# Pool branch by source tile with early loads, paired attention scores, and the final norm moved beside the last expert pair

## The diff under test

It edits three places. (1) Pool: its loads, one bias table and the cached keys and values are issued in the projection block; products go by source tile, with a band 144 columns wide that also holds the neighbours' share, summed into PSUM banks that zero products open; two groups sit in the two 64-row halves of a bank, and `w_pool` is multiplied from both halves. (2) Attention: queries are no longer zero-padded; units are ordered in pairs of heads, and the pair's score products use rows 0 to 63 and 64 to 127 of PE; a pair uses PSUM banks 0 to 3. (3) Experts: in the last pair both gate/up products come first, then `down_rest`, then both down products; sums of all tokens up to the pair before are loaded, normalised and stored meanwhile; the last pair's rows are added, gathered, normalised and scattered to `y_all` by index.

```diff
+    # projection block, SP
+    sp.wait_ge(proj_evac, last_of[5] + 1)
+    sp.wait_ge(shifted, len(by_block))
+    load_table(sp, 0)
+    sp.dma_start(winmask, k_winmask).then_inc(att_in, 16)
     ...
+    sp.wait_ge(proj_mm, last_of[6] + 1)
+    sp.dma_start(band, k_band).then_inc(pool_in, 16)
+    sp.dma_start(ck, cache_k).then_inc(att_in, 16)
+    sp.dma_start(cv, cache_v).then_inc(att_in, 16)
     # pool block, PE
-    for n, (s, b) in enumerate(terms):
-        last = nc.tensor.matmul(bank(t % 2)[0:PD, g * P:(g + 1) * P], pin[:, s, g * PD:(g + 1) * PD],
-                                band[:, g * 6 + b, :], start=(n == 0), stop=(n == len(terms) - 1))
+    for s in range(NT):
+        if s == 0:
+            pe.wait_ge(zeroed, 1)
+            for n in ZEROED:
+                nc.tensor.matmul(bank(n), ident, zeros, start=True, stop=False)
+        for a, b, at, kind in span_of(s):
+            for g in range(PG):
+                row = PD * (g % 2)
+                col = 3 * (g // 2) * BANK
+                last = nc.tensor.matmul(ps[row:row + PD, col + a:col + b], pin[:, s, g * PD:(g + 1) * PD], band[:, g * 4 + kind, at:at + b - a],
     ...
+def span_of(s):
+    if s == CTX_TILE:
+        return [(LAT, TOK, HALO, 3)]
+    lo, hi = max(0, s * P - HALO), min(LAT, (s + 1) * P + HALO)
+    kind = 1 if s == 0 else 2 if s == CTX_TILE - 1 else 0
+    cuts = [lo] + [c for c in range(BANK, LAT, BANK) if lo < c < hi] + [hi]
+    return [(a, b, a - s * P + HALO, kind) for a, b in zip(cuts, cuts[1:])]
     # attention block, PE
-    if i >= 2:
-        pe.wait_ge(s_read, i - 1)
-    q = qaT[:, h, t * P:(t + 1) * P]
-    base = 2 * (i % 2)
+def score(p):
+    if p:
+        pe.wait_ge(s_read, 2 * p)
+    pair = [(HD * n, 2 * n) + att[2 * p + n] for n in range(2)]
     ...
+    for row, base, h, t, r0, _, _ in pair:
+        nc.tensor.matmul(bank(base), qaT[row:row + HD, h // 2, t * P:(t + 1) * P],
+                         kaT[row:row + HD, h // 2, r0 * GRID_W:r0 * GRID_W + BANK], start=True, stop=True)
     ...
+    for p in range(len(att) // 2):
+        if p + 1 < len(att) // 2:
+            score(p + 1)
+        turn(2 * p)
+        if p:
+            weigh(2 * p - 1)
+        turn(2 * p + 1)
+        weigh(2 * p)
     # expert block, SP, PE and POOL
+def final(turn):
+    for t in range(NT):
+        sp.dma_start(z[t], moe_sum[t * P:(t + 1) * P, :]).then_inc(sums_in[t // 3], 16)
+    for t in range(NT):
+        sp.wait_ge(z_out, NT * turn + t + 1)
+        sp.dma_start(y_all[t * P:(t + 1) * P, :], z[t]).then_inc(y_stored, 16)
+    sp.wait_ge(y_stored, 16 * NT * (turn + 1))
     ...
+    used = over_count(pe)
+    down(NE - 2)
+    down(NE - 1)
     ...
+    add_rows(3 * PAIRS - 3)
+    add_rows(3 * PAIRS - 2)
+    pool.wait_ge(x_turned, 3 * PAIRS)
+    pool.wait_ge(y_added, 16 * ADDS)
+    for n, q in enumerate(range(3 * PAIRS - 3, 3 * PAIRS)):
+        pool.indirect_dma_start(xs[n], None, moe_sum, bass.IndirectOffsetOnAxis(row_ids[:, y_list(q):y_list(q) + 1], 0)).then_inc(last_in[n], 16)
+    pool.wait_ge(y_stored, 16 * NT)
+    for n, q in enumerate(range(3 * PAIRS - 3, 3 * PAIRS)):
+        pool.wait_ge(l_out, n + 1)
+        if n:
+            pool.wait_ge(last_stored, 16 * n)
+        pool.indirect_dma_start(y_all, bass.IndirectOffsetOnAxis(row_ids[:, y_list(q):y_list(q) + 1], 0), xs[n], None).then_inc(last_stored, 16)
     # expert block, DVE, last pair
+    silu(NE - 2)
+    silu(NE - 1)
+    batch(0, 0)
+    outputs(3 * PAIRS - 3)
+    batch(1, 0)
+    outputs(3 * PAIRS - 2)
+    batch(2, 0)
+    outputs(3 * PAIRS - 1)
+    dve.wait_ge(last_in[2], 16)
+    v.tensor_tensor(xs[2], xs[2], yo[1], ALU.add).then_inc(l_sum, 1)
+    for n in range(3):
+        finish(n)
+def batch(b, turn):
+    c = slice(3 * b, 3 * b + 3)
+    dve.wait_ge(z_sq, NT * turn + 3 * b + 3)
+    v.tensor_scalar(fs[:, 0, c], fs[:, 0, c], 1.0 / D, EPS, ALU.mult, ALU.add).then_inc(z_mean, 1)
+    dve.wait_ge(z_guess, ZS * turn + b + 1)
+    newton(st, fs[:, 2, c], fs[:, 3, c], fs[:, 0, c])
+    for t in range(3 * b, 3 * b + 3):
+        v.scalar_tensor_tensor(out=z[t], in0=z[t], scalar=fs[:, 2, t:t + 1], in1=fn, op0=ALU.mult, op1=ALU.mult).then_inc(z_out, 1)
```

More of the change, by code:

```diff
@@ L53 @@
 WINDOWS = (2, 4, 8, 16)
+HALO = max(WINDOWS) // 2
+WIDE = P + 2 * HALO
 N_GATES = 16
@@ L391, in program @@
         after_mlstm_in = ar.at
-        qaT, kaT = ar.take([HEADS, TOK]), ar.take([3, TOK])
+        qaT, kaT = ar.take([3, TOK]), ar.take([3, TOK + P])
         va = ar.take([NT, AW])
@@ L440, in sums_after, with place, load_table @@
             return parts_after(i - 2)
+        late = after_proj + len(wring) * KD * AW
+        end_free = SB_COLUMNS - NT * MW
+        HALF_RING = KD * AW
+        def place(at, shape):
+            return Arena(sb, SB_COLUMNS).put(at).take(shape)
+        band = place(after_proj, [PG * 4, WIDE])
+        pr = [place(after_proj + n * SW_, [SW_]) for n in range(2)]
+        pt = [place(after_proj + n, [SW_ // P, P]) for n in (2 * SW_, HALF_RING + TAB_SLOTS * GRID_W)]
+        ck, cv = (place(after_proj + 3 * SW_ + n * AW, [AW]) for n in range(2))
+        pT = place(after_proj + HALF_RING, [2, TOK])
+        kc_nat = place(after_proj + HALF_RING + 2 * TOK, [AW])
+        stat = place(after_proj + HALF_RING + 2 * TOK + AW, [HEADS * NT, 4])
+        winmask = place(late, [TAB_SLOTS, GRID_W])
+        wp = place(late + TAB_SLOTS * GRID_W, [2, PD])
+        ps_row = place(late + TAB_SLOTS * GRID_W + 2 * PD, [PW])
+        tab1_at = late + TAB_SLOTS * GRID_W + 2 * PD + PW
+        tab = [place(n, [TAB_SLOTS, GRID_W]) for n in (end_free - TAB_SLOTS * GRID_W, tab1_at, tab1_at + TAB_SLOTS * GRID_W, after_proj + HALF_RING)]
+        BIAS_AT = late + D + MW + 12 + 2 * BANK
+        assert 2 * PG * 2 * WIDE <= 3 * SW_ and 3 * SW_ + 2 * AW <= HALF_RING and tab1_at <= BIAS_AT
+        assert 2 * TOK + AW + HEADS * NT * 4 <= HALF_RING and TAB_SLOTS * GRID_W + SW_ <= 2 * TOK
+        assert tab1_at + 2 * TAB_SLOTS * GRID_W <= end_free - TAB_SLOTS * GRID_W >= ar.at
+        att_in, tab_in = sem("att_in"), [sem(f"tab_in{n}") for n in range(4)]
+        pool_in, rpb_spread = sem("pool_in"), sem("rpb_spread")
+        def load_table(sp, h):
+            for half in range(2):
+                for s0, n, dr in ((0, EDGE_SLOTS, 1 - half), (EDGE_SLOTS, INNER_ROWS, 3 - half)):
+                    src = bass.AP(rpb_rows.tensor, (h * RPB_R + dr) * GRID_W * PADW + GRID_W - 1,
+                                  [[PADW - 1, GRID_W], [GRID_W * PADW, n], [1, GRID_W]])
+                    sp.dma_start(tab[h % 4][GRID_W * half:GRID_W * (half + 1), s0:s0 + n, :], src).then_inc(tab_in[h % 4], 16)
         assert last_of[3] > EVERY * REST + 2 and CCP_AT + KD * 32 <= after_mlstm_in - 2 * NT * 64
@@ L561, in _ @@
                             scale = float(MD) ** -0.5 if c0 == C_QB else 1.0
[L562 to L568, removed]
+                        if groups[g][0] == "T":
+                            dst = qaT if c0 == C_QA else kaT
+                            ins = nc.vector.tensor_scalar(dst[:, b, t0:t0 + tn], p[:, 0:tn], bias, scale, ALU.add, ALU.mult)
                         else:
@@ L620, in program @@
         ar.at = after_proj
[L623 to L645, removed]
@@ L660, in _ @@
             def _(sp):
[L661 to L667, removed]
+                sp.dma_start(out_v, va[:, CTX_TILE, :]).then_inc(out_stored, 16)
+                for h in (1, 2):
+                    load_table(sp, h)
             @block.gpsimd
@@ L671, in _ @@
                 nc.clear_and_free_semaphores(first_sems)
+                pool.wait_ge(att_in, 48)
+                for h in range(2):
+                    pool.wait_ge(tab_in[h], 64)
+                    masked(h)
             @block.tensor
             def _(pe):
[L675 to L679, removed]
[L680 to L694 removed]
@@ new lines, in _ @@
+                pe.wait_ge(att_in, 48)
+                for j in range(3):
+                    nc.tensor.transpose(bank(6)[:, j * P:(j + 1) * P], ck[:, j * P:(j + 1) * P], ident)
+                for j in range(3):
+                    last = nc.tensor.transpose(bank(7)[:, j * P:(j + 1) * P], kaT[:, j, LAT:TOK], ident)
+                last.then_inc(ck_turned, 1)
+                pe.wait_ge(pool_in, 64)
+                for s in range(NT):
[4 more added lines that the diff above has]
+                    for a, b, at, kind in span_of(s):
+                        for g in range(PG):
+                            row = PD * (g % 2)
+                            col = 3 * (g // 2) * BANK
+                            last = nc.tensor.matmul(ps[row:row + PD, col + a:col + b], pin[:, s, g * PD:(g + 1) * PD], band[:, g * 4 + kind, at:at + b - a],
+                                                    start=(s == CTX_TILE), stop=(s, b) in ((4, BANK), (7, LAT), (8, TOK)))
+                    if s in (4, 7, 8):
+                        last.then_inc(pool_mm, 1)
@@ new lines, in _ @@
```

(175 more changed lines are left out.)

197 lines of the change are left out of this document (94 added, 103 removed).

## The program it belongs to

```python
def neighborhood_attention(q, k, v, ck, cv, rpb):      # 6 heads of 64
    # each latent token sees 8 grid rows of keys, plus 128 cached keys
    s_loc = einsum(q, k_window) * scale + bias(rpb)    # masked outside 16 columns
    s_ctx = einsum(q, ck) * scale
    p = softmax(concat([s_loc, s_ctx], -1))
    return p_loc @ v_window + p_ctx @ cv

def multiscale_pool(u, w_pool, pool_scale):            # 4 groups of 64, windows 2/4/8/16
    outs = [mean(u[g], window g, centred, clipped) - u[g] for g in range(4)]
    return einsum('btgc,gce->btge', stack(outs), w_pool) * pool_scale

def trunk_layer(...):
    ...
    mixed = concatenate([out_a, out_b, out_c], -1) @ w_out
    x = x + g1 * mixed
    h2 = rms_norm(x, norm2) * (1 + sc2) + sh2
    x = x + g2 * grouped_moe(h2)                       # 16 experts, top 2 of one group
    return x

y = rms_norm(x, final_norm)
```

## The kernel as it stood

| what | us |
|---|---|
| time, median of 3 runs (1579.41 to 1583.56) | 1582.14 |
| the profiled execution's own time | 1586.08 |
| its span in the trace | 1584.4 |
| PE busy in the span | 1398.8 (88%) |
| pool stage, 443.0 to 488.5: PE busy | 33.67 of 45.50 |
| attention, 488.5 to 646.0: PE / DVE / ACT busy | 152.24 / 98.64 / 74.97 of 157.50 |
| last expert pair, 1472 to 1534: PE busy | 61.99 of 62.00 |
| after the last product, 1534 to 1584.4: PE busy | 0.00 of 50.40 |

### One profiled run, no edit

The page is one execution under the profiler, slowest core; times in us unless marked ns, Lnnn a source line. Parts: engine busy times, 40 slices in busy tenths (PEclk is TensorE's granted clock), DMA queues, the critical chain, the costliest instruction groups (busy, mean ns, idle before and its releaser), DMA issues. The chain is left out here.

```text
span 1584.4 us, 16826 instructions
## 1 busy us (share of the span) xinstructions
PE 1398.8 (88%) x6802; PEld 989.6 (62%) x6802; DVE 531.2 (34%) x1249; ACT 293.7 (19%) x642; POOL 180.6 (11%) x134
## 2 busy tenths in 40 slices
PE   3899999999979999767599994799999999999970
PEld 2445445545767888647545553787797877977840
DVE  2321451111104666668733335322212122122113
ACT  5200000221003444423511111110100000001003
POOL 0200000000001100054000000412112021120110
PEclk9999999999989999879799996699999999999985
DMA  9695321010031320001152266259677596785526
GB/s 338 223 190 182 113 93 41 0 40 29 0 95 32 40 36 7 21 11 62 35 197 80 80 225 239 80 147 308 197 265 256 194 305 200 240 278 193 174 29 243
DMA packets 121610, 218.64 MB, mean 138 GB/s; under 512 B 40805, under 2 KB 50789, under 8 KB 121383
## 3 DMA queue, kind: packets, MB, share of 16 engines
q1 hardware_dynamic: 108475, 184.26, 35.9%
q0 software_dynamic: 9808, 33.20, 8.1%
q10 hardware_dynamic: 3248, 0.08, 0.1%
HBM read 186.89 MB, written 33.70 MB: 139 GB/s over the span
## 5 line engine op out<-in xcount | busy, mean ns | idle before, releaser
L1581 PEld LDWEIGHTS ps<-sb 128*128 128x128 f32 x2048 | 334.5, 191 | 6.2 <-issue 6.2
L1581 PE MATMUL ps<-sb 128*128 128x192 f32 x2048 | 338.1, 328 | 0.0
L498 PE MATMUL ps<-sb 128*128 128x512 f32 (+1 forms) x576 | 191.8, 494 | 3.7 <-PEq L229 3.7
L501 PE MATMUL ps<-sb 128*128 128x384 f32 (+1 forms) x576 | 175.0, 464 | 0.0
L498 PEld LDWEIGHTS ps<-sb 128*128 128x128 f32 x576 | 95.5, 193 | 102.2 <-issue 98.5
L501 PEld LDWEIGHTS ps<-sb 128*128 128x128 f32 x576 | 108.5, 190 | 67.0 <-DVE sb L577 2.6
L1512 PE MATMUL ps<-sb 128*128 128x512 f32 x288 | 134.2, 622 | 0.0
L1898 DVE TENSOR_TENSOR sb<-ps,sb 128x192 f32<-128x192 f32 x64 | 22.9, 358 | 295.2 <-ACT sb L1704 295.2
L1597 PE MATMUL ps<-sb 128*128 128x512 f32 x256 | 112.5, 592 | 0.0
L1447 POOL DMA_INDIRECT moe_sum<-sb x32 | 56.2, 1755 | 426.8 <-DVE sb L1916 350.6
L1512 PEld LDWEIGHTS ps<-sb 128*128 128x128 f32 x288 | 56.7, 202 | 65.7 <-issue 65.7
(11 more groups left out here) (295 smaller groups left out, 1476.7 us busy)
## 6 DMA issues: line engine op xcount, KB each, us to landing
sb<-in_w_gate SPq DMA_DIRECT2D x16, 2048.0 KB, 8.5
sb<-in_w_up SPq DMA_DIRECT2D x16, 2048.0 KB, 13.8
sb<-in_w_down SPq DMA_DIRECT2D x32, 1024.0 KB, 10.8
sb<-in_w_ada SPq DMA_DIRECT2D x12, 2048.0 KB, 18.3
sb<-in_w_in SPq DMA_DIRECT2D x7, 1536.0 KB, 7.2
sb<-in_x_all SPq DMA_DIRECT2D x18, 512.0 KB, 7.1
h_rows<-sb POOLq DMA_DIRECT2D x12, 512.0 KB, 6.1
moe_sum<-sb SPq DMA_DIRECT2D x9, 512.0 KB, 2.6
```

Of the source, the lines that this page charges most:

```text
L498: last = nc.tensor.matmul(bank(i % U_BANKS)[0:m, 0:tn], w[:, k, b * m:(b + 1) * m], hT[:, k, t0:t0 + tn], start=(k == 0), stop=(k == KD - 1))
L501: last = nc.tensor.matmul(bank(i % U_BANKS)[:, 0:m], hT[:, k, t0:t0 + P], w[:, k, 0:m], start=(k == 0), stop=(k == KD - 1))
L1581: last = nc.tensor.matmul(bank(f % 2)[:, n * CAP:(n + 1) * CAP], gate_w(w_of[odd], n, k, f), xT[:, k, odd * CAP:(odd + 1) * CAP], start=(k ...
```

## On the chip

Change in run time: -3.1%.

The changed kernel takes 1532.46 us (median of 4 runs, 1527.02 to 1534.17), beside 1580.99 us for the kernel before on the same chip: a ratio of 0.9686, 95% interval 0.9655 to 0.9716, or 48.5 us less. The profiled execution took 1534.17 us, its span 1532.5 us.

| stretch | before, us | after, us | saved |
|---|---|---|---|
| start to the end of the projection | 443.4 | 442.3 | 1.1 |
| end of the projection to the first score | 45.1 | 17.5 | 27.6 |
| first score to the end of attention | 157.1 | 143.8 | 13.3 |
| end of attention to the last product | 888.4 | 888.8 | -0.4 |
| last product to the end | 50.4 | 40.1 | 10.3 |

The account below looks back on a forecast made before the run. The prediction took PE, or what PE waits for, to bound all three places; savings of 21 (pool), 24 (attention) and 17 us (tail) sum to 62 us, giving 1521 us, range 1500 to 1545.

Parts of the forecast that it names:

- Pool stage: Projection's end to first score: about 24 us instead of 45, 21 saved, by earlier loads and fewer instructions.
- a wait of 10 us: Between projection and first score: 10 of 45 us wait for loads; issued under the projection, that wait goes.
- the products: Pool: 168 of 272 instructions remain at about 0.12 us each; zero products and transposes add 4 us.
- the expert rest: Experts: column halves seem to overlap, 32 instructions of 512 columns in 7.1 us, where 16 full ones take 7.0.
- Attention: Attention: overlapping 64-row score products of two heads save 26 us in all; with some DVE waits, 24 counted.
- a pair costs what one unit cost: Attention scores: if heads overlap, 0.65 us saved on 24 ten-row units, about 0.45 on 24 eight-row ones.
- The rival of the forecast: Attention: no row-half overlap, pairs wait for DVE, 127 us; about 1670 us in all; slower had chance 0.03.
- Tail: After the last product: 50 us without PE work; loads, norms and stores move under the pair, 17 saved.
- what stays: Tail: last indexed adds, three gathers, a norm and three serial scatters of about 5 us each, roughly 33 us.

## Review

### Why the prediction was right in its direction and range, and where its terms were off

The forecast was 1521 us with a range of 1500 to 1545; measured were 1532.46 us. It summed three savings, 21 + 24 + 17 = 62 us, where 48.5 were gained (51.9 between the two profiled executions, to which the stretches below belong). **The main cause of the gain is what was forecast: three stretches in series, each limited by PE or by what PE waits for, became shorter: from the projection's end to the first score 45.1 to 17.5 us, attention 157.1 to 143.8 us, from the last product to the end 50.4 to 40.1 us.** With experts and final norm put back the kernel took 1541.42 us, so the last stretch is worth 9.0 us and the first two 41.0 of the 1582.43 us that the kernel before took beside it; nothing between attention and the last product moved by more than half a microsecond. That the total came within 11.5 us of the forecast is in part luck: the pool stage saved 6.6 us more than its term, which hid part of the 17.4 us by which the other two fell short.

*Pool stage (forecast 21 saved, measured 27.6).* Taking the loads forward was forecast to remove a wait of 10 us. With the loads put back to the start of the pool stage the kernel took 1545.09 us, 12.6 us more, and PE waited 15.2 us. The mis-sized term is the products: 168 of 272 instructions were to remain, at about 0.12 us each, as before. (The traces have 160 of 256, and 8 zero products, which changes that term by 1 us.) Measured were 0.055 us for the 88 band instructions (4.94 us), because the groups alternate between the two 64-column halves of PE's array and overlap; with one half's products all ahead of the other's the same 88 took 9.27 us. The prediction saw this overlap for attention and for the expert rest, and did not apply it here. The 72 instructions behind them, which use the two halves of PE's rows, took 6.5 us, 0.09 us each; no run takes that part by itself.

*Attention (forecast 24 saved, measured 13.3).* The mechanism was right: score products of two heads in the two halves of PE's rows overlap. The scores of two units that see ten grid rows of keys took 1.49 us where they had taken 2.62; when both heads were made to use rows 0 to 63, so that the odd head scores with the even head's queries and keys, four 512-column instructions took 3.58 us instead of 1.87 at the same clock. The Trainium skill, page "TensorEngine Tiling (Array Packing)", section "Tiling Modes", says that tiles of the array work independently, with loads and products of different tiles in parallel, each tied to its own partitions. The traces agree in both directions, 1.8 times for row halves and 1.9 for column halves.

Two sizes were off, and these are the terms that failed here. First, the step "a pair costs what one unit cost" holds to 1.49 us against 1.31, and transposes and gaps grew a little: a ten-row pair comes every 5.56 us against 6.5, 0.94 saved where 1.3 were forecast. In the undisturbed last third of attention the scores of the context tile, the last of each pair of heads, lie 44.8 us apart from one pair of heads to the next, in the timeline of PE of the changed kernel:

```profile
552.75 0.49 PE L812 MATMUL ps<-sb 64*128 64x128 f32 x4
...
597.55 0.49 PE L812 MATMUL ps<-sb 64*128 64x128 f32 x4
```

In the kernel before, five heads lie between the context scores of the first head and those of the sixth, in its timeline of PE:

```profile
512.50 0.39 PE L782 MATMUL ps<-sb 128*128 128x128 f32 x2
...
639.83 0.39 PE L782 MATMUL ps<-sb 128*128 128x128 f32 x2
```

That is 127.3 us for five heads, 50.9 for two. So 6.1 us are saved for each pair of heads, 18 for three, not 24. Second, some 5 us were lost to the clock, which the prediction left out. It was granted at 0.50 from about 457 to 477 us. Before it fell PE ran the pool's second product, 64 rows by 64 columns, and was busy for 2.7 of the 3.0 us from 453.5 to 456.5; after the fall it stood 2.5 us for the first scores to be read. With identity products, whose sums nobody reads, put into those places the clock stayed at 1.00 and attention took 138.3 us, 5.5 less, although 6 us of the added products lie within it. A second stretch at 0.50, 3.5 us from 514.6, did not occur in that kernel; nothing had been put there, and what set it off stays open.

The rival of the forecast, that row halves do not overlap and each pair waits for DVE with its four score banks, fell: in all of attention PE waited three times for the banks, at the second pair and at the two changes of heads, 5.1 us together where 127 were counted.

*Tail (forecast 17 saved, measured 10.3).* The moved loads, norms and stores cost nothing, as forecast. The term that failed is what stays: it took 40.1 us and not 33. It took 14.0 us from the last product until the first gathered tile was squared, 3.5 until its mean was taken, 3.3 to its scatter, 12.3 for the three scatters and 7.0 to the end. Two things were not in the sum. The first gathered tile is normalised only after the third has been gathered and added, because DVE takes that sum first: its square was done at 1506.4, its mean came at 1510.0, 3.5 us later, in the timeline of the changed kernel:

```profile
1506.25 0.19 ACT L1878 ACTIVATION_READ_ACCUMULATOR sb<-sb 128x1 f32 x1
1508.82 1.23 DVE L2119 TENSOR_TENSOR sb<-sb 128x1024 f32<-128x1024 f32 x1 [12.97 <-DMA sb<-moe_sum,sb]
1509.96 0.15 DVE L2066 TENSOR_SCALAR sb<-sb 128x1 f32<-128x1 f32 x1
```

And from 1525.5, 4.0 us after the last scatter's start, the busy time by windows of the changed kernel shows no engine and no DMA busy for 7 us until the span's end:

```profile
1525.50:1532.50 7.00, 0.00 (x0) 0.00 (x0) 0.00 (x0) 0.00 (x0) 0.00 (x0) 0.50 0.00 0
```

The kernel before ended some 3 us after the start of its last store, but it has such a stretch as well, between the last add and the reload of the sums, in its windows:

```profile
1547.50:1555.00 7.50, 0.00 (x0) 0.00 (x0) 0.00 (x0) 0.00 (x0) 0.00 (x0) 0.50 0.00 0
```

So these microseconds are not new; they were part of the 50 us and were not counted among what stays. In both kernels the branch on the number of further expert chunks and the end of the expert block lie at that place. With both heads' scores on rows 0 to 63, where the branch was taken and a further chunk computed, the same block ended within 1.5 us of its last store's transfer, so its end by itself need not take 7 us; whether the branch that is passed over does was not tested. The three scatters, 4.1 us apart instead of 5, gave about 3 us back.

### What to carry to other kernels

Where products use only half of PE's rows or of its columns, give the other half to an independent product close by in the order: here that was worth nearly a factor of two, in both directions. Size each term of a forecast with the same mechanism throughout, and read the granted clock of the stage that follows a removed wait: a stage begun at half clock gives part of a gain back. When work is moved under a longer stage, count what is left to run after it, stretches in which the trace shows nothing busy included (7 us here), since nothing hides it any more.

### What the runs showed of the hardware that was not expected

The order inside a pair did not matter for row halves: four instructions of one head ahead of four of the other gave the same 1.50 us as alternating ones, while 44 instructions of one column half ahead of the other's did not overlap (9.27 us against 4.94).

With both heads' scores on rows 0 to 63 the granted clock stayed at 0.50 through all of attention although PE was busy in 118.67 of 120 us (480 to 600), and attention took 302 us. With scores on both halves it rose to 1.00 at about 477 us and, but for 3.5 us, stayed there. What of the difference between the two kernels sets the level was not tested.
